# Order changes around the row scaling, the first pair, branch B's gate and the last rows of a hybrid attention block

### Which function is being tuned?

```python
h = rms_norm(x, norm_pre)
qA, fA, iA, gA, qB, kB, vB, gB, aB, zA, zB = split(h @ w_in)      # x: 2048 x 1024 per core
forget = lb + (1 - lb) * sigmoid(fA)
o_a = gated_linear_attention(silu(qA) * 128**-0.5, 1 - forget, iA, log(forget))     # 4 heads of 128
o_a = head_rms_norm(o_a, head_norm_a) * silu(gA)
log_alpha = log_sigmoid(aB @ w_gla_up + b_gla) / 16
o_b = gated_linear_attention(qB * 64**-0.5, kB, vB, log_alpha)                      # 4 heads, dk 64, dv 128
o_b = head_rms_norm(o_b, head_norm_b) * silu(gB)
y = sigmoid(zA) * (o_a @ w_branch_a) + sigmoid(zB) * (o_b @ w_branch_b)
x = x + rms_norm(y @ w_out, norm_post)
x = x + sigmoid(x @ w_ple_gate) * rms_norm(p @ w_ple, norm_ple)
```

### Which lines change?

Scaling of rows: the eight loads are issued at pairs 5 to 8 and not 7 to 10, the scaling at pairs 6 to 9 and not 8 to 11, Wb's rows first; the loads of Wza and Wzb move from pair 8 to pair 10. First pair and pair 1: blocks 4 and 5 use buffers 2 and 3 and not 0 and 1; their logs and scans come earlier, ScalarE's x_squares later. Branch B: the gate's logits and log go ahead of k (and in odd half-slices ahead of q as well). Rows t < 12: x1 is added by VectorE in halves and no longer by GpSimd. Last rows: the gate of row 11 goes ahead of the output projection of row 12, with other banks.

```diff
-                sp.dma_start(out=stage[k % 2], in_=wab_d[:, k, :]).then_inc(d_stg[k % 2], 16)
+                sp.dma_start(out=stage[n % 2], in_=wab_d[:, (n + 4) % 8, :]).then_inc(d_stg[n % 2], 16)
...
-                if p == 7:
-                    staged(0)
-                    staged(1)
-                elif 8 <= p < 11:
-                    staged(2 * (p - 7))
-                    staged(2 * (p - 7) + 1)
+                if 5 <= p < 9:
+                    staged(2 * (p - 5))
+                    staged(2 * (p - 5) + 1)
...
-                if p == 8:
+                if p == 10:
                     pool.wait_ge(p_v, 16)            # then the loads of Wza and Wzb
...
-                if 8 <= p < 12:
-                    scaled_rows(2 * (p - 8))
-                    scaled_rows(2 * (p - 8) + 1)
+                if 6 <= p < 10:
+                    scaled_rows(2 * (p - 6))
+                    scaled_rows(2 * (p - 6) + 1)
...
-                x1_rows(t)                           # GpSimd; 128x1024
...
# ScalarE, first pair
+            log_A(4, 2, 0)
+            log_A(5, 3, 1)
             x_squares(2, range(0, 4))
+            decays_A(4, 2, 0)
+            decays_A(5, 3, 1)
             o_squares(0)
-            log_A(4, 0, 0)
-            log_A(5, 1, 1)
             x_log(2)
             x_rstd(2)
-            decays_A(4, 0, 0)
-            decays_A(5, 1, 1)
-            q_gate(5, 1, 3)
+            q_gate(5, 3, 3)
...
-                    if p == 1:
-                        x_squares(3, range(0, 4))    # now behind the two out_gates
...
# ScalarE, B
                         low_rank(s, bk[2])
-                    q_k_B(j0, bk[0], bk[1])
+                        q_B(j0, bk[0])
...
                     log_B(j0, i, bk[2])
+                    if i == 1:
+                        q_B(j0, bk[0])
+                    k_B(j0, bk[1])
...
# VectorE, first pair
+            block_scan(4, 1, 0, 2)
+            block_scan(5, 1, 1, 3)
             gate_o(0)
             state(0)
             mask_scores(1)
             copy_v(1, 1)
-            block_scan(4, 1, 0, 0)
-            block_scan(5, 1, 1, 1)
...
# VectorE, rows
+                    else:
+                        dve.wait_ge(d_xc[t % 2], 16 * (t // 2 + 1))
+                    dve.wait_ge(v_yn, 2 * t + hf + 1)
+                    dve.tensor_tensor(out=xC(t)[:, hs], in0=xC(t)[:, hs], in1=yo(t)[:, hs],
+                                      op=ALU.add).then_inc(v_x1, 1)
...
# TensorE, last rows
-            y_proj(12, (v_yn, 2 * 11 + 1))
-            gate_proj(11, (v_en, 2 * ne - 1))
+            gate_proj(11, (v_yn, 2 * 11 + 1))
+            y_proj(12, (v_en, 2 * ne - 1))
```

More of the change, by code:

```diff
@@ L227, in build_nc @@
             sem(n) for n in ("p_za", "p_zb", "p_oa", "p_ob", "a_za", "a_zb", "v_ya", "v_yb", "g_yp")]
-        p_y, a_ysq, v_ym, g_yr, v_yn, g_x1, a_x1b, p_xtr, a_x1T = [
-            sem(n) for n in ("p_y", "a_ysq", "v_ym", "g_yr", "v_yn", "g_x1", "a_x1b", "p_xtr", "a_x1T")]
+        p_y, a_ysq, v_ym, g_yr, v_yn, a_x1b, p_xtr, a_x1T = [
+            sem(n) for n in ("p_y", "a_ysq", "v_ym", "g_yr", "v_yn", "a_x1b", "p_xtr", "a_x1T")]
         p_e, a_esq, v_em, g_er, v_en, p_gt, a_gt, v_ge, v_out = [
@@ L267, in keys_turned, with staged @@
                 sp.dma_start_transpose(out=kt(s)[:, :, b, :], in_=kT[s % 2][:, b, :]).then_inc(d_kt[s % 2], 16)
-            def staged(k):
-                if k < 2:
+            def staged(n):
+                if n < 2:
                     sp.wait_ge(v_hT, 24)
                 else:
-                    sp.wait_ge(g_wab, k - 1)
-                sp.dma_start(out=stage[k % 2], in_=wab_d[:, k, :]).then_inc(d_stg[k % 2], 16)
+                    sp.wait_ge(g_wab, n - 1)
+                sp.dma_start(out=stage[n % 2], in_=wab_d[:, (n + 4) % 8, :]).then_inc(d_stg[n % 2], 16)
             x_slice(1)
@@ L377, in o_normed, with scaled_rows @@
                                    op=ALU.mult).then_inc(g_oT, 1)
-            def scaled_rows(k):
-                pool.wait_ge(d_stg[k % 2], 16 * (k // 2 + 1))
+            def scaled_rows(n):
+                pool.wait_ge(d_stg[n % 2], 16 * (n // 2 + 1))
+                k = (n + 4) % 8
                 if k == 0:
@@ L390, in scaled_rows @@
                 o_, sc = (Wa[:, k, :], hna2[:, k:k + 1]) if k < 4 else (Wb[:, k - 4, :], hnb[:, k - 4:k - 3])
-                pool.tensor_scalar(out=o_, in0=stage[k % 2], scalar1=sc, scalar2=0.0, op0=ALU.mult,
+                pool.tensor_scalar(out=o_, in0=stage[n % 2], scalar1=sc, scalar2=0.0, op0=ALU.mult,
                                    op1=ALU.add).then_inc(g_wab, 1)
@@ L491, in power @@
                 pool.tensor_tensor(out=dst, in0=src, in1=nhalf, op=ALU.pow).then_inc(done, 1)
[L493 to L496, removed]
             ne = 0
@@ L539, in q_gate @@
                 act.wait_ge(p_q, j + 1)
-                if j >= 4:
+                if j >= 6:
                     act.wait_ge(v_qT, j - 1)
+                elif j >= 4:
+                    act.wait_ge(v_qT, j - 3)
                 act.activation(out=qs[e], in_=bankf(bank), func=AF.Silu).then_inc(a_q, 1)
@@ L546, in f_gate @@
                 act.wait_ge(p_f, j + 1)
-                if j >= 4:
+                if j >= 6:
                     act.wait_ge(v_kT, j - 1)
+                elif j >= 4:
+                    act.wait_ge(v_kT, j - 3)
                 act.activation(out=tf[e], in_=bankf(bank), func=AF.Tanh, scale=0.5).then_inc(a_f, 1)
@@ L566, in low_rank, with q_B @@
                 act.activation(out=aT, in_=bankf(bank), func=AF.Copy).then_inc(a_aT, 1)
-            def q_k_B(j, bq, bk):
+            def q_B(j, bq):
                 act.wait_ge(p_q, j + 1)
@@ L571, in q_k_B, with k_B @@
                 act.activation(out=qs[0], in_=bankf(bq), func=AF.Copy).then_inc(a_q, 1)
+            def k_B(j, bk):
                 act.wait_ge(p_f, j + 1)
@@ L577, in log_B @@
                 act.wait_ge(p_z, j - 15)
+                act.wait_ge(v_kT, j)
                 act.activation(out=lf[0], in_=bankf(bz), func=AF.Exp, scale=-1.0, bias=nbgl[:, b:b + 1]).then_inc(a_ez, 1)
@@ L656, in _ @@
             tile_decays(0)
-            f_gate(4, 0, 0)
-            f_gate(5, 1, 1)
+            f_gate(4, 2, 0)
+            f_gate(5, 3, 1)
             out_gate(0, 3)
@@ L663, in _ @@
             out_gate(3, 7)
-            q_gate(4, 0, 2)
+            q_gate(4, 2, 2)
+            log_A(4, 2, 0)
+            log_A(5, 3, 1)
             x_squares(2, range(0, 4))
+            decays_A(4, 2, 0)
+            decays_A(5, 3, 1)
             o_squares(0)
-            log_A(4, 0, 0)
-            log_A(5, 1, 1)
             x_log(2)
             x_rstd(2)
-            decays_A(4, 0, 0)
-            decays_A(5, 1, 1)
-            q_gate(5, 1, 3)
+            q_gate(5, 3, 3)
             out_gate(4, 0)
@@ L705, in _ @@
                     out_gate(2 * hh + 1, 1)
+                    if p == 1:
+                        x_squares(3, range(0, 4))
                 else:
@@ L778, in cast_x1 @@
                     act.wait_ge(g_oT, 32)
-                act.wait_ge(g_x1, t + 1)
+                act.wait_ge(v_x1, 2 * (t + 1))
                 if t >= 1:
@@ L786, in cast_x1_halves @@
                     hs = slice(hf * 512, (hf + 1) * 512)
-                    act.wait_ge(v_x1, 2 * (t - 12) + hf + 1)
+                    act.wait_ge(v_x1, 2 * t + hf + 1)
                     if hf == 0 and t == 12:
@@ L825, in _ @@
             e_squares(11, ne)
+            row_gates(11)
             y_squares(12)
-            row_gates(11)
             y_square(13, 0)
@@ L885, in scan @@
                 if j < 16:
-                    if j >= 4:
+                    if j >= 6:
                         dve.wait_ge(v_qT, j - 1)
+                    elif j >= 4:
+                        dve.wait_ge(v_qT, j - 3)
                 else:
@@ L1004, in _ @@
             copy_v(1, 1)
-            block_scan(4, 1, 0, 0)
-            block_scan(5, 1, 1, 1)
+            k_decayed(4, 1, 0, 2)
+            k_decayed(5, 1, 1, 3)
+            q_decayed(4, 1, 0, 2)
             h_norm(2, range(0, 2))
[L1008 to L1012, removed]
+            q_decayed(5, 1, 1, 3)
+            columns = {1: (2, (2, 5), (5, 6), (6, 8)), 2: (3, None, None, (0, 2)), 3: (3, (2, 5), (5, 6), (6, 8))}
             def h_columns(p, place):
@@ L1038, in _ @@
                 copy_v(G1, 1 if hh < 8 else bk[1])
-                h_columns(p, 2)
                 if hh < 8:
@@ L1042, in _ @@
                     k_decayed(j0 + 1, s, 2 * i + 1, 1)
+                    h_columns(p, 2)
                     q_decayed(j0, s, 2 * i, 0)
@@ L1049, in _ @@
                     k_decayed(j0, s, i, 0)
-                h_columns(p, 3)
             def weigh(n):
@@ L1099, in y_rows @@
                         dve.wait_ge(d_xl[t - 12], 16)
-                        dve.wait_ge(v_yn, 2 * t + hf + 1)
```

(34 more changed lines are left out.)

### What did one profiled run look like?

How to read it: one execution, slowest core, us unless ns; L and a number is a source line. 1 busy time by engine, 2 the same in 40 slices (tenths; PEclk the granted TensorE clock), 3 DMA queues, 4 the chain that set the end, 5 groups by cost and what they waited for, 6 DMA issues and landing times.

```text
span 621.8 us, 10651 instructions; the slowest of 8 cores (610.6 to 621.8 us)
## 1 busy us (share of the span) xinstructions
PE 562.0 (90%) x2910; PEld 251.5 (40%) x2910; DVE 351.8 (57%) x610; ACT 348.4 (56%) x587; POOL 192.6 (31%) x192
## 2 busy tenths in 40 slices
PE   2858797999999959999899989999999999999896
PEld 0323342444444424444344434444444444444342
DVE  0467875997777626766434224545345545455476
ACT  5476675778877746878625353343334344443464
POOL 2012132314333334443523352223323233333200
PEclk9989897999999978999999999999999999999999
DMA  7997400018500895200650582213422231221232
GB/s 163 172 202 204 150 6 13 18 18 134 93 18 9 145 192 165 76 10 10 101 113 1 119 171 68 85 50 69 85 85 70 85 72 48 85 74 47 85 132 106
DMA packets 38888, 55.19 MB, mean 89 GB/s; under 512 B 27440, under 2 KB 27824, under 8 KB 37296
## 3 DMA queue, kind: packets, MB, share of 16 engines
q1 hardware_dynamic: 35088, 37.05, 21.7%
q0 software_dynamic: 3744, 17.47, 17.1%
HBM read 57.29 MB, written 8.39 MB: 106 GB/s over the span
## 4 chain that ended last, share of the span: by engine, by line
PE 63%; DMA 16%; issue 5%; ACT 5%; DVE 5%; POOL 2%; SPq 2%; DVEq 0%; ACTq 0%; POOLq 0%
PE bank L1171 45%; PE bank L1202 12%; DMA stage<-w_ab 4%; DMA x1T<-x1b 3%; DMA xT<-xT 3%; DMA WAv<-w_A 2%; DMA WAq<-w_A 2%; DMA xC<-x 2%; DVE hT L854 1%; POOL xC L496 1%; PE bank L1233 1%; SPq L267 1%; PE bank L1247 1%; PE bank L1219 1%; DVE cE L890 1%
## 5 line engine op out<-in xcount | busy, mean ns | idle before, releaser
L404 POOL TENSOR_TENSOR ypT<-ta,tb 128x512 bf16<-128x512 f32 x32 | 40.6, 1268 | 80.4 <-DVE tb L1059 80.4
L1171 PE MATMUL bank<-Wg,x1T 128*128 128x512 bf16 x256 | 57.7, 379 | 5.8 <-DMA x1T<-x1b 5.8
L1056 DVE TENSOR_TENSOR ta<-ta,bank 128x512 f32<-128x512 f32 x32 | 22.0, 688 | 70.9 <-PE bank L1171 66.7
L1171 PE MATMUL bank<-hT,Wza 128*128 128x512 bf16 x256 | 60.5, 379 | 0.4 <-issue 0.3
L1171 PE MATMUL bank<-hT,Wzb 128*128 128x512 bf16 x256 | 60.5, 379 | 0.0
L366 POOL TENSOR_TENSOR U<-Gst,dec 128x512 bf16<-128x512 f32 (+1 forms) x30 | 25.5, 851 | 112.1 <-DVE Gst L949 94.8
L1171 PE MATMUL bank<-Wout,ypT 128*128 128x512 bf16 x256 | 58.0, 379 | 1.6 <-POOL ypT L404 1.6
L933 DVE TENSOR_TENSOR smk<-bank,maskcs 128x512 bf16<-128x512 f32 x32 | 22.0, 687 | 30.9 <-PE bank L1234 30.9
L1171 PEld LDWEIGHTS bank<-Wg,x1T 128*128 128x128 bf16 x256 | 24.5, 97 | 36.8 <-issue 8.6
L611 ACT ACTIVATE sqo<-bank 128x512 bf16<-128x512 f32 x32 | 18.9, 589 | 35.5 <-DVE u L959 35.5
L491 POOL TENSOR_TENSOR sty<-sty,nhalf 128x1 f32<-128x1 f32 x16 | 8.8, 550 | 94.5 <-DVE sty L1086 94.5
(11 more groups left out here) (147 smaller groups left out, 1156.2 us busy)
## 6 DMA issues: line engine op xcount, KB each, us to landing
xT<-xT SPq DMA_DIRECT2D x16, 512.0 KB, 7.2
xC<-x SPq DMA_DIRECT2D x16, 512.0 KB, 4.2
out<-yo SPq DMA_DIRECT2D x12, 512.0 KB, 2.9
stage<-w_ab SPq DMA_DIRECT2D x8, 512.0 KB, 7.5
Wza<-w_z POOLq DMA_DIRECT2D x2, 1024.0 KB, 19.5
Wzb<-w_z POOLq DMA_DIRECT2D x2, 1024.0 KB, 25.8
Wout<-w_out POOLq DMA_DIRECT2D x2, 1024.0 KB, 12.6
Wg<-w_g POOLq DMA_DIRECT2D x2, 1024.0 KB, 16.4
```

Of the source, the lines that this page charges most:

```text
L404: pool.tensor_tensor(out=ypT[s % 2][:, fb, :], in0=ta[n % 2], in1=tb[n % 2], op=ALU.add).then_inc(g_yp, 1)
L1056: dve.tensor_tensor(out=ta[n % 2], in0=ta[n % 2], in1=bankf(unit_bank(n, 2)), op=ALU.mult).then_inc(v_ya, 1)
L1171: ins = pe.matmul(out, lhsT=l, rhs=r, start=(i == 0), stop=(i == n - 1))
```

### How long did it take before?

| what | before |
|---|---|
| measured | 624.25 us, median of 3 runs (lowest 623.82) |
| profiled execution | 623.4 us; slowest core's span 621.8 us |
| PE busy | 562.0 us, 90% of the span |
| DVE, ACT, POOL busy | 351.8, 348.4, 192.6 us |
| PE idle and granted clock, 62 to 107 us | 7.36 of 45 us, 0.85 |
| the same, 222 to 233 us | 6.56 of 11 us, 0.70 |
| the same, 233 to 265 us | 0.64 of 32 us, 0.94 |
| the same, 375 to 595 us | 4.82 of 220 us, 1.00 |
| GpSimd's x1 addition, 128x1024 (L496) | 2353 ns each, 12 times |
| VectorE's x1 addition, 128x512 (L1101) | 0.69 us each |

### What did the forecast say?

TensorE was taken as the bound, busy 562.0 of 621.8 us. Terms of 8 to 9, 4, 3 and 1 us took 624 to 607.5 us, said as 609 us for new small waits; range 602 to 617 us.

### Did it help?

New time over old: 1.0241, so slower.

The changed kernel takes 640.04 us (median of 4 runs, 639.43 to 641.3); beside it the kernel before took 625.0 us. The ratio is 1.0241, 95% interval 1.0214 to 1.0268: slower by 2.4%, where 609 us had been forecast.

The account below looks back on a forecast made before the run.

Parts of the forecast that it names:

- Scaling the rows sooner removes a GpSimd stall that reaches TensorE (8 to 9 us): Row scaling: GpSimd's 6.67 us stage-load wait goes, TensorE's 6.56 us idle with it, matmuls behind lose 2 to 3 less.
- The loads of Wza and Wzb two pairs later cost nothing: Wza and Wzb loads: two pairs later they help remove the row-scaling wait; no cost was put in the sum.
- its strongest way to a slower time: DMA collision at Wza and Wzb before use, VectorE at first row's late x: about 626 us; over 2% slower, chance 0.03.
- Branch B's reorder gains 1 us: Branch B's pairs: the reordering was given a gain of 1 us.
- The first pair gains 4 us of 8: First pairs: TensorE's 3.13 and 2.13 us gate waits and about 2.8 us of slow matmuls shrink; 4 of 8 us.
- x1 by halves and the last rows gain 3 us: Rows: transpose starts about 1 us earlier; waits for it (5.8 us) and for GpSimd's sum (1.6 us) shrink; 3 us.
- The other half of the named way to a slower time: Rows: VectorE stands at the first row's late x load (365.3 us) before freeing TensorE's banks; part of the 626 us case.

Follow-up runs that it names:

- the four variants: Changed kernel with one edit each: keys before the 4 MB loads, 621.49 us; branch B's order back, 627.64; both, 606.31; ScalarE's order alone back, 631.51.

### Why was the prediction wrong?

The measured outcome, 2.4% slower, has two causes of nearly the same kind: work that became ready too late because something else was put ahead of it. They add, and each was shown by taking it out. The larger one is the place of the 4 MB of weights Wza and Wzb. At pair 10 GpSimd issues them 1.5 us ahead of the small transpose of the keys that TensorE needs 10 us later. The transpose moves only 0.13 MB, but in 544 packets, and these alternate one for one with the 576 packets of the loads. So it lands after 27.7 us instead of 2.4 us, with the last of the loads, and TensorE idles 17.9 us and then runs at a lower granted clock (0.85) for some 13 us. With these loads alone moved behind the landed transpose (and so behind the head normalisation in GpSimd's program), the kernel took 621.49 us, beside 626.56 us for the kernel before. The second is branch B's order: with it alone put back, the kernel took 627.64 us, and with both, 606.31 us.

Point by point:

- **Scaling the rows sooner removes a GpSimd stall that reaches TensorE (8 to 9 us): right in kind and nearly in size.** The stage loads now land in 4.4 us at most. With branch B's order put back, pairs 8 and 9 take 28.6 us against 36.2 before, 7.6 us. Whether the sooner rows or the later loads removed the stall was not tried apart.
- **The loads of Wza and Wzb two pairs later cost nothing: the step that failed most.** The prediction looked for trouble at the place where these weights are used, and named a new DMA collision there as its strongest way to a slower time. There was none there: from the first matmul with Wza to the first output projection it is 54.6 us before and after. What was hit was the other traffic of those 27 us. The trace of before had shown it twice. There a key transpose took 19.9 us, issued at 216.65 us among the same loads, but it was pair 8's, and TensorE came to those keys only at 248.85 us, 32 us later. And the transpose whose keys TensorE needed 9 us after its issue, pair 7's, had been issued just ahead of the loads, by 0.70 us, as GpSimd had a buffer to clear first; it landed in time. Two pairs later the transpose beside the loads is again one with little time (pair 9's, needed 10 us after its issue), there is no buffer to clear, and the loads come first, by 1.45 us. It costs 19.3 us: pairs 10 and 11 took 51.1 us, and 31.8 us with the keys ahead of the loads.
- **Branch B's reorder gains 1 us: wrong in sign, and by about 15 us.** TensorE waits 12.9 us in 8 waits for ScalarE's copy of k, because ScalarE runs in order and a table load (1.28 us), Exp and Ln now stand ahead of the copy that frees the bank for v. It also waits 4.1 us in 4 waits for the low-rank copy. Moving only ScalarE's copies back ahead of the log took about 10 us off. The prediction had seen the log move sooner and had not followed what it moved later. Nor did the sooner log help: the decays that use it stand behind ScalarE's wait of 4.62 us for TensorE's norm sums of the second tile, which TensorE makes behind v's projection and a gate's, and these start only once k is copied.
- **The first pair gains 4 us of 8: right in kind, too small.** From the first key scores to pair 6 the mean of the cores fell from 114.5 to 104.1 us. The waits for the gates fell from 5.3 to 0.6 us on core 2, and from 62 to 107 us the granted clock rose from 0.85 to 1.00 there. On the other cores it had been 0.89 to 0.96, and they won about as much, so the clock is the smaller part; in these 45 us the traces show 247 matmuls on core 2 where there had been 199. Which move of this part gave how much was not tried.
- **x1 by halves and the last rows gain 3 us: right in sign, the size is not settled.** The rows to the end went from 264.6 to 262.0 us, and in the four variants, which have the same rows, they take 261.6 to 263.3 us; the single cores of the kernel before spread from 259.9 to 268.4. The other half of the named way to a slower time, VectorE standing at the first row's x load ahead of the work that frees TensorE's banks, did happen, once: 2.4 us of TensorE's waiting for VectorE's product ta, and 4.7 us in the kernel without the two losses.

The gains that were forecast (16 to 17 us) are there: without the two losses the kernel is faster than the one before by 3.3%, or 20 us, and by 16.7 us in the mean of the cores' profiled spans. That its 606.31 us lies so near to the 607.5 us of the sum is in part luck, since the first pair gave some 10 us for 4, and the rows and branch B's order less than their terms. What was missing from the sum was the price of what was moved later.

The Trainium skill, "ScalarE: Activation LUTs", section "What ACT_TABLE_LOAD costs", gives about 1283 ns for a table load like the one now ahead of the copy of k, and some 1380 ns more for draining. The trace agrees on the load, 1.28 us. Of a drain it shows nothing: in pair 7 the squares ahead of the load (sqo) end 0.02 us before its start, and the Exp behind it starts 0.01 us after its end. So the load counts with 1.28 us here, as measured.

### What carries over to other kernels?

A reorder moves something later for everything that it moves sooner: list what now stands behind, in each engine's queue and among the transfers, and from the trace the distance from its issue to its need. Before large loads are moved, look which small transfers are issued in the time that they take to land, and whether those have that much time; count them in packets and not in bytes alone. Issuing the urgent one first lengthened no other stretch by more than 1.5 us here and was worth 20 us. An early result is worth something only if the in-order engine that uses it also comes to it early.

### What did the runs show of the hardware?

A transpose of keys on SyncE's queue, 2.4 us by itself, does not overtake 4 MB of loads that GpSimd's queue issued up to 1.5 us earlier: it landed 27.7 us after its issue, within 0.2 us of the last load. With the keys issued first, the next transpose, issued in the midst of the loads at 250.6 us, took 17.1 us, and the one in the kernel before took 19.9 us; they landed 0.7 and 0.5 us after the last load. So the end of the loads set when a transpose landed, not its own issue.

The packets show how. The transpose that follows alone in the changed kernel (core 6, 269 to 275 us) is 544 packets with 0.13 MB:

```profile
q1 hardware_dynamic: 544, 0.13, 10.8%
...
ktB<-kT SPq DMA_TRANSPOSE x1, 2.4
```

The 4 MB of loads are 576 packets. While both are in flight they run in equal numbers (252 to 256 us; queue, packets, MB, share of 16 engines):

```profile
q0 software_dynamic: 97, 0.67, 91.0%
q1 hardware_dynamic: 95, 0.02, 4.3%
```

In the other stretches of 4 us from 244 to 260 us it is 73 packets of the loads and 72 of the transpose, 95 and 96, 106 and 108.

The Trainium skill, "DMA: Bandwidth & Descriptors", section "Queues, rings and completion order", states that each DMA engine takes turns between the queue rows that have work, a packet at a time. The trace agrees, by these counts: with 544 packets against 576, a transpose that takes turns is through only when nearly all of the loads are. A transpose in fewer packets, or loads in more and smaller ones, was not tried.
